# Re-ordering the units of a round and five sequences at the edges of a one-core two-block network

**Trace summary.** The page is one execution under the profiler, slowest core; times in us unless marked ns, Lnnn a source line. Parts: engine busy times, 40 slices in busy tenths (PEclk is TensorE's granted clock), DMA queues, the critical chain, the costliest instruction groups (busy, mean ns, idle before and its releaser), DMA issues.

```text
span 1789.0 us, 20987 instructions
## 1 busy us (share of the span) xinstructions
PE 1688.9 (94%) x7944; PEld 1359.6 (76%) x7944; DVE 1127.9 (63%) x1520; ACT 841.1 (47%) x1365; POOL 367.2 (21%) x299
## 2 busy tenths in 40 slices
PE   6888999999989999999988899999899899999998
PEld 4766778777767788787866678887688688888886
DVE  6677777887777575756567767776556553434343
ACT  5656656656624354435354434447354442323232
POOL 0354554445531000000006112230220200000001
PEclk9889999999999999999999999999999999999999
DMA  3633444344312222222222232232233233333332
GB/s 106 182 113 112 131 126 133 118 142 124 89 44 81 57 71 71 78 76 71 60 83 65 71 80 67 60 81 92 74 91 103 86 95 95 95 96 104 95 95 71
DMA packets 260107, 164.58 MB, mean 92 GB/s; under 512 B 26910, under 2 KB 249287, under 8 KB 258983
## 3 DMA queue, kind: packets, MB, share of 16 engines
q1 hardware_dynamic: 260006, 163.25, 31.8%
HBM read 160.86 MB, written 2.36 MB: 91 GB/s over the span
## 4 chain that ended last, share of the span: by engine, by line
PE 71%; DVE 14%; ACT 6%; issue 4%; POOL 2%; DMA 2%; SPq 0%; DVEq 0%; ACTq 0%; POOLq 0%
PE stream L79 20%; PE stream L81 19%; PE stream L80 19%; DVE weights_lo L147 2%; DVE ssd_x L995 2%; ACT weights_hi L137 1%; PE q L1977 1%; PE q L2001 1%; PE q L79 1%; PE q L788 1%; PE q L81 1%; PE q L80 1%; POOL h_sum_of_squares L220 1%; DVE ssd_m L1073 1%; PE q L817 1%
## 5 line engine op out<-in xcount | busy, mean ns | idle before, releaser
L79 PE MATMUL stream<-u_lo,weights_hi 128*128 128x512 f32 (+2 forms) x1312 | 532.7, 406 | 11.7 <-DVE u_lo L249 4.5
L81 PE MATMUL stream<-u_hi,weights_hi 128*128 128x512 f32 (+2 forms) x1312 | 515.7, 393 | 0.0
L80 PE MATMUL stream<-u_hi,weights_lo 128*128 128x512 f32 (+2 forms) x1312 | 515.4, 393 | 0.0
L147 DVE TENSOR_TENSOR weights_lo<-weights_raw,weights_hi 128x1024 fp32r<-128x1024 f32 (+4 forms) x269 | 330.4, 1229 | 281.0 <-ACT weights_hi L137 280.8
L137 ACT ACTIVATE weights_hi<-weights_raw 128x1024 fp32r<-128x1024 f32 (+4 forms) x269 | 268.6, 1000 | 458.4 <-PE stream L81 431.2
L79 PEld LDWEIGHTS stream<-u_lo,weights_hi 128*128 128x128 f32 (+2 forms) x1312 | 248.7, 190 | 77.8 <-issue 9.7
L80 PEld LDWEIGHTS stream<-u_hi,weights_lo 128*128 128x128 f32 (+2 forms) x1312 | 248.3, 189 | 54.8 <-issue 4.9
L81 PEld LDWEIGHTS stream<-u_hi,weights_hi 128*128 128x128 f32 (+2 forms) x1312 | 247.5, 189 | 55.3 <-issue 0.5
L217 POOL COPY h_sum_of_squares<-h_squares 128x512 f32<-128x512 f32 x5 | 3.2, 649 | 790.9 <-ACT h_squares L205 790.9
L79 PE MATMUL stream<-mlp_a_lo,weights_hi 128*128 128x512 f32 x256 | 100.2, 391 | 0.0
L81 PE MATMUL stream<-mlp_a_hi,weights_hi 128*128 128x512 f32 x256 | 99.7, 389 | 0.0
(11 more groups left out here) (468 smaller groups left out, 2891.1 us busy)
## 6 DMA issues: line engine op xcount, KB each, us to landing
weights_raw<-in_w_mlp_dram SPq DMA_DIRECT2D x64, 512.0 KB, 3.8
weights_raw<-in_ssd_w_in_dram SPq DMA_DIRECT2D x48, 512.0 KB, 4.1
weights_raw<-in_gla_w_in_dram SPq DMA_DIRECT2D x40, 512.0 KB, 3.8
ssd_cum_steps<-ssd_cum_rows SPq DMA_DIRECT2D x32, 512.0 KB, 5.0
weights_raw<-in_w_in_dram SPq DMA_DIRECT2D x29, 512.0 KB, 3.8
ssd_exp_cum<-ssd_cum_pairs SPq DMA_DIRECT2D x16, 512.0 KB, 7.6
weights_raw<-in_ssd_w_out_dram SPq DMA_DIRECT2D x16, 512.0 KB, 3.6
weights_raw<-in_gla_w_out_dram SPq DMA_DIRECT2D x13, 512.0 KB, 3.4
```

The source lines that it names most:

```text
L79: pe.matmul(out, lh, rl, start=first, stop=False, skip_group_check=skip)
L80: pe.matmul(out, ll, rh, start=False, stop=False, skip_group_check=skip)
L81: return pe.matmul(out, lh, rh, start=False, stop=last, skip_group_check=skip)
L147: dve.tensor_tensor(lo, raw_view(c, n), hi.bitcast(F32), ALU.subtract).then_inc(c.w_split, 1)
```

**Old kernel.**

| what | value |
|---|---|
| median of 3 runs | 1791.13 us |
| profiled execution | 1790.72 us, span 1789.0 us, granted TensorE clock 0.981 |
| TensorE matmul busy | 1688.9 us (94%) |
| TensorE weight load busy | 1359.6 us (76%) |
| VectorE busy | 1127.9 us (63%) |
| ScalarE busy | 841.1 us (47%) |
| GpSimd busy | 367.2 us (21%) |
| chain that ended last | TensorE 71%, VectorE 14%, ScalarE 6%, issue 4%, GpSimd 2%, DMA 2% |

**Task.**

```python
def ssd_mixer(u, w_in, conv_w, conv_b, dt_bias, a_log, d_skip, gnorm, w_out):
    z, xbc, dt = jnp.split(u @ w_in, [D_INNER, D_INNER + SSD_CONV_DIM], axis=-1)
    xbc = jax.nn.silu(dwconv(xbc, conv_w, conv_b)).astype(f32)
    xh, bm, cm = jnp.split(xbc, [D_INNER, D_INNER + SSD_GROUPS * SSD_STATE], axis=-1)
    ...
    y = (ssd_scan(xh, dt[:, :, 0], a[0], bm, cm)
         + rev(ssd_scan(rev(xh), rev(dt[:, :, 1]), a[1], rev(bm), rev(cm)))
         + xh * d_skip.astype(f32)[:, None])
    y = y.reshape(bsz, seq, D_INNER) * jax.nn.silu(z.astype(f32))
    y = rmsnorm(y.reshape(bsz, seq, SSD_GROUPS, D_INNER // SSD_GROUPS), gnorm.reshape(SSD_GROUPS, -1))
    return y.reshape(bsz, seq, D_INNER).astype(u.dtype) @ w_out
```

**Modification.** The units of a full SSD round come as second half of the output of group i - 4, x, x, z1 of group i - 1, first half of the output of group i - 3, B, C, z0 of group i. TensorE streams the first x unit of round 1 ahead of its wait for the convolutions of round 0. VectorE does `assemble(g, 0)` at the start of slot 7, ahead of the convolution of C, where slot 7 has no output unit. At the end of SSD the scaled rests are made behind all four additions of an output unit. At the end of GLA ScalarE scales both tiles of a unit ahead of their squares. In the projection behind GLA, VectorE's rotary-key work of step 6 stands ahead of that step's weight split.

```diff
--- before.py
+++ after.py
@@ -282,9 +282,12 @@
 SSD_SLOTS = 8
 RING = 6
 SSD_ROUNDS = SG + 2
-SSD_AT = {(g, half): (g + 3, 4 + 3 * half) for g in range(SG - 3) for half in range(2)}
+SSD_AT = {(g, half): (g + 3 + half, 4 - 4 * half) for g in range(SG - 3) for half in range(2)}
 SSD_AT.update({(SG - 3, 0): (SG, 2), (SG - 3, 1): (SG, 5), (SG - 2, 0): (SG + 1, 0), (SG - 2, 1): (SG + 1, 2),
                (SG - 1, 0): (SG + 1, 4), (SG - 1, 1): (SG + 1, 7)})
+SSD_CONV = {1: 0, 2: 1, 5: 2, 6: 3}
+SSD_Z = {(g, 7): (g, 0) for g in range(SG)}
+SSD_Z.update({(g + 1, 3): (g, 1) for g in range(SG)})
 SSD_OUT = {at: unit for unit, at in SSD_AT.items()}
 
 
@@ -303,10 +306,11 @@
                 g, half = SSD_OUT[i, k]
                 v = w_out[g * GW:(g + 1) * GW, half * 512:half * 512 + 512].rearrange("(k p) m -> p k m", p=P)
                 add_units(c, [v], 4)
-            elif k in (0, 1) and 0 < i <= SG:
-                add_units(c, [kview((i - 1) * GW + k * P)], 1)
-            elif k in (2, 3, 5, 6) and i < SG:
-                add_units(c, [kview({2: X0 + i * GW, 3: X0 + i * GW + P, 5: B0 + i * P, 6: C0 + i * P}[k])], 1)
+            elif (i, k) in SSD_Z:
+                g, p = SSD_Z[i, k]
+                add_units(c, [kview(g * GW + p * P)], 1)
+            elif k in SSD_CONV and i < SG:
+                add_units(c, [kview((X0 + i * GW, X0 + i * GW + P, B0 + i * P, C0 + i * P)[SSD_CONV[k]])], 1)
             else:
                 continue
             plan[i, k] = n
@@ -601,7 +605,7 @@
              "states", "y_inter", "exp_cum_ready", "assembled",
              "squared", "square_sums", "rstd_ready", "normed", "y_rounded", "y_rest"))
         G = range(SG)
-        CONV = {2: 0, 3: 1, 5: 2, 6: 3}
+        CONV = SSD_CONV
         CUT = {(0, 7): ((0, 0), (0, 1)), (1, 0): ((0, 2), (0, 3))}
         JOIN = {(1, 0): ((0, 0), (0, 1)), (1, 1): ((0, 2), (0, 3))}
         DECAY = {(1, 1): ((0, 0), (0, 1)), (1, 2): ((0, 2), (0, 3))}
@@ -819,6 +823,8 @@
                 if g not in G:
                     continue
                 if k == 0:
+                    if g == 0:
+                        stream_products(c, pe, unit_in(1, 1), lambda j: c.uh[:, j, :], lambda j: c.ul[:, j, :])
                     pe.wait_ge(s_silu, g + 1)
                     if g == 0:
                         pe.wait_ge(s_v, 17)
@@ -874,12 +880,13 @@
                     act.wait_ge(s_v, 17)
                     act.activation(cumc[:, :, :], cumc[:, :, :], ACT.Exp).then_inc(s_a, 1)
                     act.activation(flat(et), q[0][:, 0:NT * 64], ACT.Exp).then_inc(s_a, 1)
-                if pk in (0, 1) and pi - 1 in G:
+                if (pi, pk) in SSD_Z:
                     t = tile_of(pi, pk)
+                    zg, p = SSD_Z[pi, pk]
                     act.wait_ge(c.tile_done, t + 1)
-                    if pi >= 3:
-                        act.wait_ge(s_fin, 6 * (pi - 2))
-                    act.activation(zs[:, (pi - 1) % 2, pk, :], bank(c, t)[:, :], ACT.Copy)\
+                    if zg >= 2:
+                        act.wait_ge(s_fin, 6 * (zg - 1))
+                    act.activation(zs[:, zg % 2, p, :], bank(c, t)[:, :], ACT.Copy)\
                        .then_inc(c.bank_free[t % SB], 1)
                 if unit_in(i, k) is not None:
                     split_hi(c, act, unit_in(i, k) + 2)
@@ -941,7 +948,7 @@
                         both = bct[:, 0:2 + i % 2:1 + i % 2, :]
                         act.activation(both, both, ACT.Silu).then_inc(s_silu, 1)
                     if g in G:
-                        act.wait_ge(*free_value(c, tile_of(i, 1)))
+                        act.wait_ge(*free_value(c, tile_of(i, 3)))
                         act.activation(zs[:, g % 2, :, :], zs[:, g % 2, :, :], ACT.Silu).then_inc(s_zsilu, 1)
                     if i < NI - 1:
                         act.preload_act_table_set(LN_EXP)
@@ -984,6 +991,9 @@
             for i, k in slots:
                 g, f = i - 1, i - 2
                 pi, pk = before(i, k)
+                alone = k == 7 and g in G and (i, k) not in SSD_OUT
+                if alone:
+                    assemble(g, 0)
                 if pi in G and pk in CONV:
                     cj = CONV[pk]
                     t, ct = tile_of(pi, pk), conv_tile(pi, cj)
@@ -1017,10 +1027,9 @@
                     of, half = SSD_OUT[pi, pk]
                     for j in range(1, 4):
                         close(pi, pk, j)
-                        if of == SG - 1:
-                            scale_rest(c, dve, nx, half * 4 + j - 1)
                     if of == SG - 1:
-                        scale_rest(c, dve, nx, half * 4 + 3)
+                        for j in range(4):
+                            scale_rest(c, dve, nx, half * 4 + j)
                 if (i, k) == (NI - 1, 0):
                     assemble(f, 1)
                 if unit_in(i, k) is not None:
@@ -1089,7 +1098,7 @@
                         dve.wait_ge(s_st, 7 * g + 3 * j)
                         dve.tensor_tensor(st[:, j, :], st[:, j, :], q[2 + j % 2][:, :], ALU.add)\
                            .then_inc(s_st, 1)
-                if k == 7 and g in G:
+                if k == 7 and g in G and not alone:
                     assemble(g, 0)
             next_fine(c, dve, nx)
 
@@ -1353,8 +1362,9 @@
                 if GLA_OUT.get((pi, pk), (0,))[0] == GH - 1:
                     _, m0, tiles = GLA_OUT[pi, pk]
                     for m in range(m0, m0 + tiles):
+                        scale_tile(c, act, nx, m, free_value(c, out_tile(GH - 1, m)))
+                    for m in range(m0, m0 + tiles):
                         final = free_value(c, out_tile(GH - 1, m))
-                        scale_tile(c, act, nx, m, final)
                         square_tile(c, act, m, final)
                         square_tile(c, act, m, final, gain)
                 if k == 0 and f in G:
@@ -1811,6 +1821,18 @@
                     dve.wait_ge(c.tile_done, t + 1)
                     dve.tensor_tensor(lat[:, k - 1, :], bank(c, t)[:, :], c.rstd, ALU.mult)\
                        .then_inc(c.bank_free[t % SB], 1)
+                if k == 6:
+                    dve.wait_ge(s_ta, 1)
+                    dve.tensor_scalar(tbl[:, :], tbl[:, :], cst[:, 2:3], None, ALU.mult).then_inc(s_tb, 1)
+                    dve.wait_ge(s_tb, 12)
+                    dve.wait_ge(c.tile_done, t + 1)
+                    dve.tensor_tensor(krt[:, :], bank(c, t)[:, :], tbl[:, :], ALU.mult)\
+                       .then_inc(c.bank_free[t % SB], 1)
+                    dve.wait_ge(*free_value(c, t))
+                    dve.tensor_tensor(krt[:, :], krt[:, :], c.rstd, ALU.mult).then_inc(s_tb, 1)
+
+                    dve.tensor_scalar(tbl[:, :], tbl[:, :], float(QN + QR) ** -0.5, None, ALU.mult)\
+                       .then_inc(s_tb, 1)
                 if k < N:
                     split_lo(c, dve, n0 + k + 2)
                 if k == 1:
@@ -1852,18 +1874,6 @@
                     lo, hi, src = ((cql, cqh, lat[:, 0:3, :]), (ckl, ckh, lat[:, 3:5, :]))[e]
                     dve.tensor_tensor(lo[:, :, :], src, hi[:, :, :].bitcast(F32), ALU.subtract)\
                        .then_inc(s_ll, 1)
-                if k == 6:
-                    dve.wait_ge(s_ta, 1)
...
-                       .then_inc(s_tb, 1)
                 if k == 8:
                     dve.wait_ge(s_kh, 1)
                     dve.tensor_copy(ks[64:P, 1, :], q[2][64:P, :]).then_inc(s_kl, 1)
```

**After the run.** The edit cost 1.2% of the run time.

The changed kernel took 1812.28 us, the median of 4 runs (1809.90 to 1815.33), against 1790.56 us before in the same comparison: a ratio of 1.012, 95% interval 1.0103 to 1.0136, so 1.2% slower. The prediction said 1773 us.

The account below looks back on a forecast made before the run. TensorE was taken as the bound in steady SSD rounds, not at the start. Waits of 12.7 - 4 + 5.3 + 2 = 16 us, plus about 5 us of clock, less 3 us, gave 18 us: 1773 us, range 1762 to 1786.

Parts of the forecast that it names:

- The wait at y_inter: TensorE's y_inter waits 12.7 us in three times for assemble; this goes, with 4 us returning ahead of the next transposes.
- assemble needs none of that, so putting it first takes the wait away: In round 1 assemble stands behind C's convolution, held by a 5.76 us transfer it does not need; first, it ends the wait.
- Steady rounds: New small waits in the steady SSD rounds were charged 3 us in all.
- The forecast of the other side: z0's bank, copied out after slot 7's silus: 1.5 us in eight rounds, again by clock; about 1797 us, slower 0.09.
- The early x unit: The x unit streamed early fills the 5.3 us wait for the first silu with 24 matmuls, 5.5 us.
- Clock: About 5 us come back, estimated from half of the 8.5 us given away by the clock from 50 to 150 us.
- The rotary edit: The 4.2 us wait for the rotary key shortens by about one weight split, taken as 2 us.
- the stage ends: The edits at the ends of SSD and GLA were taken as zero.

**Why the prediction was wrong.**

**The main cause.** The kernel became 1.2% slower, 1812.28 against 1790.56 us, because VectorE's `assemble(g, 0)` was put ahead of the convolution of C, and that in all eight rounds. With that one condition undone and the new order of units and all else kept, the kernel took 1792.13 us, ratio to before 0.9996 (0.9986 to 1.0005). In a steady round of the changed kernel VectorE is held 3.42 us ahead of `assemble`, of which 1.4 us fall behind the moment at which C's centre tap (ScalarE's part of the convolution) is ready; with the 1.6 us of its work, the convolution starts 3.0 us late, and so do the silus, the copy that frees the bank of the z0 unit, the next weight rounding and the additions that free the output banks.

**The wait at y_inter: it went away, and nothing was gained.** The prediction counted the 12.7 us that TensorE's y_inter waited for `assemble` as idle time to be had, less 4 us that it let come back at the transposes. The wait did fall to 0.7 us. But at the transposes 10.7 us came up (11.4 against 0.7 us), not 4, and with the early `assemble` as the only edit to the kernel before, 14.5 us (15.2 against 0.7 us) for 10.6 us saved (1.4 against 12.0 us), and the time rose by 0.34% (0.21 to 0.46%). The reason is a second path from C's convolution, beside the one through y_inter: the two silus, the silu of z, GpSimd's multiplication, `assemble(g, 1)`, and then the transposes. The kernel before shows how little room it left: at the end of round 1 `assemble(0, 1)` was done 0.71 us ahead of the transposes, and at the end of round 2 the transposes waited 0.67 us for it.

```profile
124.66 1.02 DVE L980 TENSOR_TENSOR ssd_state_parts<-q,ssd_exp_cum 128x384 f32<-128x384 f32 x2
126.39 1.03 PE L831 MATMUL q<-ident,ssd_x 128*128 128x128 f32 x8
...
179.98 1.06 PE L831 MATMUL q<-ident,ssd_x 128*128 128x128 f32 x8 [0.67 <-DVE ssd_state_parts L980]
```

The changed kernel's chain at the end of round 1 (start, us, what) follows that path, with `assemble` as two new links at its head:

```profile
115.08 0.75 DVE ssd_y L984
115.83 0.93 DVE ssd_state_parts L987 x2
116.76 0.67 DVE ssd_bc L1005
...
122.13 1.04 ACT ssd_bc L949
123.17 0.95 ACT ssd_z L952
124.25 1.27 POOL ssd_y L711
125.65 0.75 DVE ssd_y L984
126.39 0.94 DVE ssd_state_parts L987 x2
127.34 0.14 issue
127.47 1.94 PE q L837 x8
```

The new order of units ends the wait at y_inter without the early `assemble`: with `assemble` behind the convolution again, y_inter did not wait in rounds 1 and 2, and the transposes waited 7.7 us there.

In round 1 `assemble` stood behind a convolution held by a transfer of cumulative sums. The step "assemble needs none of that, so putting it first takes the wait away" asked what `assemble` needs and not what stands behind it in VectorE's order. The Trainium skill, page "PSUM — Partial Sum Buffer", section "Engine vs sequencer instructions", says that the queues of ScalarE, VectorE and GpSimd are strict FIFO; the trace agrees, with the convolution released at 289.04 us and begun at 292.04 us behind the waiting `assemble`.

**Steady rounds: 3 us were put in for all of them, and it was 11.7 us.** The early `assemble` applies where slot 7 has no output unit, and before that was so in three rounds. The new order moves that unit out of slot 7 in every round, so it acts in all eight. Rounds 4 to 7 grew from 57.8 to 60.7 us, 11.7 us together. With `assemble` behind the convolution in the new order they took 57.8 us; with it early in every round of the old order they took 60.2 us, and that kernel took 1809.03 us. The two edits were costed one by one, and their meeting was not.

**The forecast of the other side named the right wait, and the time missed.** It named the bank of z0, freed only behind the silus, with 1.5 us in each of eight rounds and as much again by the clock, about 1797 us. That wait is there, 7.6 us in five times, 1.51 us in each steady round, with 1.15 us behind it for the next bank and no charge by the clock. Its reason was half right: the order of units puts an output unit behind z0, but with `assemble` behind the convolution the same order has no such wait, since the copy of z0 then comes 9.6 instead of 12.5 us after the start of C's centre tap. That the 1.5 us agree is in part luck. The Trainium skill, page "Perfetto Trace Analysis", section "Optimization Strategy", says that a gap which repeats for a stretch can mean too little PSUM or SBUF for the next tile. The gap does repeat here, 2.9 us more per round, and it is for banks; yet it left when the bank was freed earlier, with three banks as before.

**The early x unit: sized at 5.3 us, worth nothing measurable.** Without this unit streamed ahead of the first transposes the changed kernel took 1812.92 instead of 1812.28 us. The wait for the first silu was 7.1 us without and 2.9 us with it, and the 4.2 us came back as a wait of 4.3 us at the first contributions, which then had no stream unit ahead of them to cover the work of VectorE.

**Clock: 5 us expected back, none came.** (It meant half of 8.5 us lost to the clock between 50 and 150 us before, which is 4.25 us, not 5.) From 50 to 200 us the granted clock was 0.93, 0.90 and 0.97 before and 0.95, 0.91 and 0.93 after: 10.0 and 10.5 us not granted. New gaps of 5.7 and 5.8 us replaced the old ones, and the transposes behind each ran at half speed (1.94 us for eight instead of 1.06 us).

**The rotary edit and the stage ends: small, and not zero.** The rotary wait fell from 4.2 to 0.7 us, more than the 2 us that were counted, but a wait of 2.6 us for the next projection came up behind it. From the GLA sums to the key the changed kernel is 3.1 us shorter, and from there to the end 1.2 us longer. The three edits outside the rounds alone took 1794.09 us, 0.12% (0.04 to 0.21%) more than before. At the end of SSD four rests in one block hold back VectorE's weight split, and the last wait for `h` is 3.2 instead of 2.2 us; at the end of GLA GpSimd gets its squares later, and the wait for their sum is 5.1 instead of 3.7 us in the changed kernel.

**What is left open.** With `assemble` behind the convolution, the new order started round 4 at 235.09 us against 237.80 us before, so the order itself seems to be worth about 2.7 us there; by the end nothing of it is left, at 1792.13 us. The order was not run alone, without the edits at the ends of the stages. From the first matmul of the norm behind SSD to the GLA sums, this kernel takes 426.4 us and the changed kernel 423.2 us with the same code, against 422.9 us before; the kernel with the three edits outside the rounds alone takes 426.6 us. What sets that was not followed. It is as large as the loss of that last kernel, so what each of the three edits costs is not shown.

**What to carry to other kernels.**

Before an instruction is moved forward on an in-order engine to end a wait, ask when its own inputs come and what now stands behind it: here 1.4 us of standing and 1.6 us of work were put in front of a chain through three engines. Taking a named wait away gains only what the next longest path leaves: follow the engine past the wait to the next place where it meets another, and read how much room there is, or how long it waits there already; here it was 0.7 us of room in one round and a wait of 0.7 us in the other. And when one edit's condition reads a table that another edit rewrites, list the rounds in which it is true after both.

**What was not expected of the hardware.**

Waits of 1.0 to 1.5 us three times in every round left the granted clock at 1.00 (the window from 300 to 350 us, with TensorE 46.39 us busy), while behind waits of 5.7 us matmuls went at half speed. In its case for a slower kernel the prediction had charged the small gaps as much again by the clock; the rows show no such charge.
